# A second copy of the residual for the gathers, and the down biases as bf16 terms inside each job

## The diff under test

`x2` moves to a tile that is also the second half of ring slot 3, and ScalarE writes a copy `x2p` in which the columns of one contraction step lie together; the gathers read it. The residual's load comes later in the queue, and the load of that half of slot 3 comes after the sums have been opened and the copies made. The table of down biases becomes three bf16 terms like the other two, made by GpSimd, and is added inside each job by two matmuls behind the down product. There are two one-hot tiles in place of one, and `half_used` counts the second down half too.

```diff
-        x2 = tile(10, TT)
+        x2 = tile(8, TT)
+        x2p = tile(10, TT)
...
-        brow, brest = WU[:, 4:6, :], WU[:, 6:8, :]
+        brow, brest = WU[:, 4:7, :], WU[:, 7, :]
...
-                        eng.dma_start(brow[rows, 0, :], A["b_gate_e"][0]).then_inc(s["bias_rows_loaded"], 16)
-                        eng.dma_start(brow[rows, 1, :], A["b_up_e"][0]).then_inc(s["bias_rows_loaded"], 16)
+                        for m, name in enumerate(["b_gate_e", "b_up_e", "b_down_e"]):
+                            eng.dma_start(brow[rows, m, :], A[name][0]).then_inc(s["bias_rows_loaded"], 16)
...
                 if i == STREAM.index(("prnn", 1)):
-                    eng.wait_ge(s["head_done"], H)
-                    for t in range(TT):
-                        eng.dma_start(x2[:, t, :], A["x"][0, t * P:(t + 1) * P, :]).then_inc(s["x_again_loaded"], 16)
-                    eng.wait_ge(s["scores_ready"], H)
-                    eng.dma_start(bdrow, A["b_down_e"][0]).then_inc(s["down_biases_loaded"], 16)
                     eng.wait_ge(s["rnn_ready"], 1)
                     expert_load("w_gate_e", 2, 1, slice(1, 2))
                 if i == STREAM.index(("patt", 1)):
                     eng.wait_ge(s["att_ready"], 4)
+                    for t in range(TT):
+                        eng.dma_start(x2[:, t, :], A["x"][0, t * P:(t + 1) * P, :]).then_inc(s["x_again_loaded"], 16)
                     expert_load("w_gate_e", 2, 0, slice(1, 2))
                     expert_load("w_up_e", 3, 0, slice(1, 2))
-                    eng.wait_ge(s["bias_row_terms"], 5)
+                    eng.wait_ge(s["bias_row_terms"], 13)
                     expert_load("w_up_e", 1, 1, slice(0, 1))
-                if i == STREAM.index(("out", 1)):
-                    expert_load("w_up_e", 3, 1, slice(1, 2))
             for q in range(NQ):
                 eng.wait_ge(s["unit_done"], unit("out", 2 * q + 1) + 1)
                 expert_load("w_down_e", 4, q, slice(0, 1))
+            eng.wait_ge(s["sums_opened"], 4)
+            eng.wait_ge(s["residual_copied"], 4)
+            expert_load("w_up_e", 3, 1, slice(1, 2))
...
+                eng.activation(x2p[:, t, c * CH:(c + 1) * CH].rearrange("s (c p) -> s c p", c=KQ),
+                               x2[:, t, c * CH:(c + 1) * CH].rearrange("s (p c) -> s c p", c=KQ), ACT.Copy
+                               ).then_inc(s["residual_copied"], 1)
...
-                    ins = eng.matmul(ps[:, c * P:(c + 1) * P], every_fourth(x2[:, t, q * CH:(q + 1) * CH], c), sel[:, t, :],
+                    ins = eng.matmul(ps[:, c * P:(c + 1) * P], x2p[:, t, q * CH + c * P:q * CH + (c + 1) * P], sel[:, t, :],
...
-            def add_bias(row, ps, done):
-                pair(ps, ohb, bpart[:, row, :], start=False, stop=True).then_inc(job[done], 1)
+            def add_bias(b, row, ps, done, swap=0):
+                pair(ps, ohb[b], bpart[:, row, :], swap=swap, start=False, stop=True).then_inc(job[done], 1)
...
-            eng.wait_ge(s["down_biases_loaded"], 16)
-            for t in range(TT):
-                for h in range(2):
-                    eng.matmul(bank[4 + 2 * t + h][:, :], gateT[:, t * P:(t + 1) * P], bdrow[:, h * CH:(h + 1) * CH],
-                               start=False, stop=True, skip_group_check=True)
...
                 down(it, i, 4, 0, bank[3], 1)
+                add_bias(0, 2, bank[3], "down_done")
                 eng.wait_ge(job["activation_out"], jobs + 2)
                 for q in range(NQ):
                     down(it, i, 5, 1, bank[1], q)
+                add_bias(1, 2, bank[1], "down_done", 1)
```

More of the change, by code:

```diff
@@ L103 @@
 final_norm_loaded
-bias_rows_loaded down_biases_loaded x_again_loaded out_stored
+bias_rows_loaded x_again_loaded residual_copied sums_opened out_stored
 identity_ready constants_ready bias_rows_cleared bias_row_terms triangle_ready job_tiles_cleared
@@ L175, in hybrid_block @@
         ys = [arena[:, 11, 0:512], arena[:, 11, 512:1024]]
-        bdrow = arena[0:NE, 11, D:2 * D]
+        scat = arena[:, 11, D:D + 512].rearrange("p (h t n) -> p h t n", h=2, t=TT)
+        junk = arena[:, 11, D + CH:D + 2 * CH]
         def rt(off, *shape):
@@ L216, in hybrid_block @@
         scv = sc[:, :, :].rearrange("p a n -> p (a n)")
-        bpart = scv[:, 0:D].bitcast(BF16).rearrange("p (m n) -> p m n", m=2)
-        scat = scv[:, D:D + 512].rearrange("p (h t n) -> p h t n", h=2, t=TT)
-        junk = scv[:, D:D + CH]
+        bpart = scv.bitcast(BF16).rearrange("p (m n) -> p m n", m=3)
         tri = wm[:, 0:P]
@@ L226, in hybrid_block @@
         ohj = sp[:, :, :].rearrange("p a n -> p (a n)")[:, 0:JOBS]
-        ohb = pvT[:, 0:JB // 2].bitcast(BF16)
+        ohb = [pvT[:, b * JB // 2:(b + 1) * JB // 2].bitcast(BF16) for b in range(2)]
         edge = [ctx.enter_context(nc.psum_tensor(f"bank{i}", [P, 512], F32)) for i in (0, 1)]
@@ L377, in second_down @@
                 for q in range(NQ):
-                    eng.wait_ge(job["half_used"], it * (10 * BODY) + (10 * i + q + 1))
+                    eng.wait_ge(job["half_used"], it * (12 * BODY) + (12 * i + q + 1))
                     expert_load("w_down_e", pair_slot(i, 5), q, expert)
@@ L385, in next_pair @@
                     for q in range(NQ):
[L386 to L391, removed]
+                        eng.wait_ge(job["half_used"], it * (12 * BODY) + (12 * i + 2 * (x - 5) + q + 1))
                         expert_load(m, pair_slot(i, x), q, expert)
@@ L405, in _ @@
             second_down(more + 1, 0, expert_of(more * (2 * BODY) + (2 * BODY + 1)))
-            eng.wait_ge(job["half_used"], more * (10 * BODY) + (10 * BODY + 3))
+            eng.wait_ge(job["half_used"], more * (12 * BODY) + (12 * BODY + 3))
             eng.dma_start(gfrow, broadcast(A["norm_final_g"], D)).then_inc(s["final_norm_loaded"], 16)
@@ L450, in _ @@
             eng.wait_ge(s["weights_ready"], H)
-            eng.wait_ge(s["bias_rows_loaded"], 16 * 6)
+            eng.wait_ge(s["bias_rows_loaded"], 16 * 9)
             eng.tensor_copy(bpart, brow).then_inc(s["bias_row_terms"], 1)
[L453 to L465, removed]
+            second, third = slice(NE, 2 * NE), slice(2 * NE, 3 * NE)
+            for m in range(3):
+                done = 1 + 4 * m
+                eng.wait_ge(s["bias_row_terms"], done)
+                eng.tensor_tensor(brest[second], brow[second, m, :], bpart[second, m, :], ALU.subtract)
+                eng.tensor_tensor(brest[third], brow[third, m, :], bpart[third, m, :], ALU.subtract
+                                  ).then_inc(s["bias_row_terms"], 1)
+                eng.wait_ge(s["bias_row_terms"], done + 1)
+                eng.tensor_copy(bpart[second, m, :], brest[second])
+                eng.tensor_copy(bpart[third, m, :], brest[third]).then_inc(s["bias_row_terms"], 1)
+                eng.wait_ge(s["bias_row_terms"], done + 2)
+                eng.tensor_tensor(brest[third], brest[third], bpart[third, m, :], ALU.subtract
+                                  ).then_inc(s["bias_row_terms"], 1)
+                eng.wait_ge(s["bias_row_terms"], done + 3)
+                eng.tensor_copy(bpart[third, m, :], brest[third]).then_inc(s["bias_row_terms"], 1)
+            eng.wait_ge(s["bias_row_terms"], 13)
             eng.wait_ge(s["weights_turned"], H)
@@ L866, in _, with expert_onehot @@
                 gated(u)
-            def expert_onehot(n):
-                eng.tensor_scalar(ohb, ones[:, 0:JB], ohj[:, n], None, ALU.mult).then_inc(job["expert_onehot"], 1)
+            def expert_onehot(b, n):
+                eng.tensor_scalar(ohb[b], ones[:, 0:JB], ohj[:, n], None, ALU.mult).then_inc(job["expert_onehot"], 1)
             eng.wait_ge(s["merged"], 4)
-            expert_onehot(slice(0, 1))
+            expert_onehot(0, slice(0, 1))
             def mean_square(t, name, count):
@@ L1035, in one_pair @@
                 up_in(0)
-                expert_onehot(column(1))
+                expert_onehot(1, column(1))
                 eng.wait_ge(job["scatter_turned"], it * BODY + (i + 1))
@@ L1055, in one_pair @@
                 if another:
-                    expert_onehot(column(2))
                     for q in range(NQ):
@@ L1059, in one_pair @@
                         input_in(q, bank[2], job["input_high" if q else "input_low"])
+                        if q == 0:
+                            eng.wait_ge(job["down_done"], n + 1)
+                            expert_onehot(0, column(2))
             with eng.Fori(0, turns) as it:
@@ L1255, in open_sum @@
                 eng.matmul(bank[4 + 2 * t + h][:, :], ident[:, :], x2[:, t, h * CH:(h + 1) * CH],
-                           start=True, stop=True, skip_group_check=True)
+                           start=True, stop=True, skip_group_check=True).then_inc(s["sums_opened"], 1)
             def every_fourth(src, c):
@@ L1286, in _ @@
             eng.wait_ge(s["early_selection"], 1)
+            eng.wait_ge(s["residual_copied"], 3)
```

(18 more changed lines are left out.)

## What the kernel has to compute

```python
merged = gates[..., 0, :] * (y_rnn @ w_proj_rnn[l]) + gates[..., 1, :] * (y_att @ w_proj_att[l])
x = x + merged @ w_out[l]
hf = rms_norm(x, norm_ffn_g[l])
x = x + moe_ffn(hf, ...)
return rms_norm(x, norm_final_g)

# moe_ffn, for the tokens of one expert e
g = xb @ w_gate_e[e] + b_gate_e[e]
u = xb @ w_up_e[e] + b_up_e[e]
g = jnp.minimum(g, SWIGLU_LIMIT)
u = jnp.clip(u, -SWIGLU_LIMIT, SWIGLU_LIMIT)
act = (u + 1.0) * (g * jax.nn.sigmoid(SWIGLU_ALPHA * g))
return act @ w_down_e[e] + b_down_e[e]
# y[token] += slot weight * that row
```

## Where the time went without the edit

| what | us |
|---|---|
| median of three runs | 1268.84 |
| the profiled execution's own time | 1268.12 |
| its span in the trace | 1266.4 |
| TensorE matmul busy | 1226.2 (97%) |
| VectorE / ScalarE / GpSimd busy | 292.4 / 175.1 / 29.6 |
| TensorE on the gathers, 512 passes | 126.2 |
| job table complete on VectorE | at 349.1 |
| mean granted TensorE clock, 350 to 360 us | 0.66 |
| moved by the queues | 452.01 MB, mean 357 GB/s |

### Profiler output for the unedited kernel

The page is one execution under the profiler, slowest core; times in us unless marked ns, Lnnn a source line. Parts: engine busy times, 40 slices in busy tenths (PEclk is TensorE's granted clock), DMA queues, the critical chain, the costliest instruction groups (busy, mean ns, idle before and its releaser), DMA issues.

```text
span 1266.4 us, 13292 instructions
## 1 busy us (share of the span) xinstructions
PE 1226.2 (97%) x5486; PEld 644.0 (51%) x5486; DVE 292.4 (23%) x597; ACT 175.1 (14%) x347; POOL 29.6 (2%) x23
## 2 busy tenths in 40 slices
PE   7999999999999999999999999999999999999996
PEld 6678888885635444453534444353444343443432
DVE  3303657351420202111020211202020211102011
ACT  3033343100100001010000101000000100010102
POOL 1000003300000000000000000000000000000000
PEclk9999999999989999999999999999999999999999
DMA  7645832677389999999999999999999999999994
GB/s 202 219 121 188 321 119 96 235 306 277 122 335 425 426 427 427 428 427 428 428 426 427 427 428 429 427 426 429 427 427 428 428 427 427 427 427 429 427 427 198
DMA packets 55575, 452.01 MB, mean 357 GB/s; under 512 B 7940, under 2 KB 9086, under 8 KB 30942
## 3 DMA queue, kind: packets, MB, share of 16 engines
q1 hardware_dynamic: 55518, 451.16, 86.4%
HBM read 450.08 MB, written 1.06 MB: 356 GB/s over the span
## 4 chain that ended last, share of the span: by engine, by line
PE 77%; DMA 19%; DVE 2%; ACT 1%; issue 1%; SPq 0%; DVEq 0%; ACTq 0%
PE bank L1305 33%; PE bank L1124 14%; PE banks L1265 8%; PE banks L1305 8%; DMA arena<-in_w_down_e 7%; DMA w_gate_sb<-in_w_down_e 7%; PE bank L1132 4%; DMA w_up_sb<-in_w_down_e 3%; PE banks L1438 2%; PE bank L1438 1%; DMA w_down_sb<-in_w_out 1%; DVE arena L860 1%; DMA w_down_sb<-in_w_in 1%; PE bank L1333 1%; PE banks L1333 1%
## 5 line engine op out<-in xcount | busy, mean ns | idle before, releaser
L1305 PE MATMUL bank<-arena 128*64 128x512 f32 x1024 | 228.7, 594 | 4.4 <-DMA arena<-in_w_up_e 4.4
L1124 PE MATMUL bank<-arena,w_down_sb 128*128 128x256 f32 x1024 | 225.6, 381 | 2.2 <-DVE arena L861 1.2
L1124 PEld LDWEIGHTS bank<-arena,w_down_sb 128*128 128x128 f32 x1024 | 194.8, 191 | 30.4 <-DVE arena L861 1.6
L1305 PEld LDWEIGHTS bank<-arena 128*64 128x64 f32 x1024 | 71.5, 137 | 142.8 <-issue 133.6
L1265 PEld LDWEIGHTS banks<-wT,arena 128*128 128x128 f32 x512 | 121.9, 328 | 12.9 <-issue 12.2
L1265 PE MATMUL banks<-wT,arena 128*128 128x128 f32 x512 | 126.2, 400 | 0.0
L1305 PE MATMUL bank<-w_gate_sb,arena 128*64 128x512 f32 x544 | 121.7, 595 | 3.9 <-DMA w_gate_sb<-in_w_down_e 2.4
L1305 PE MATMUL bank<-w_up_sb,arena 128*64 128x512 f32 x512 | 117.7, 609 | 5.1 <-issue 3.7
L1305 PE MATMUL bank<-w_down_sb,arena 128*64 128x512 f32 x480 | 107.1, 594 | 1.1 <-DMA w_down_sb<-in_w_up_e 1.1
L935 DVE TENSOR_TENSOR arena<-banks,g2T 128x512 f32<-128x512 f32 x32 | 22.1, 692 | 306.9 <-PE banks L1265 306.9
L1305 PEld LDWEIGHTS bank<-w_gate_sb,arena 128*64 128x64 f32 x544 | 37.8, 137 | 78.8 <-issue 71.2
(11 more groups left out here) (261 smaller groups left out, 751.0 us busy)
## 6 DMA issues: line engine op xcount, KB each, us to landing
arena<-in_w_gate_e SPq DMA_DIRECT2D x26, 2048.0 KB, 28.7
arena<-in_w_up_e SPq DMA_DIRECT2D x26, 2048.0 KB, 30.0
arena<-in_w_down_e SPq DMA_DIRECT2D x24, 2048.0 KB, 34.9
w_down_sb<-in_w_in SPq DMA_DIRECT2D x14, 2048.0 KB, 8.4
w_gate_sb<-in_w_gate_e SPq DMA_DIRECT2D x14, 2048.0 KB, 36.4
w_up_sb<-in_w_up_e SPq DMA_DIRECT2D x14, 2048.0 KB, 36.6
w_down_sb<-in_w_down_e SPq DMA_DIRECT2D x14, 2048.0 KB, 35.5
w_gate_sb<-in_w_down_e SPq DMA_DIRECT2D x14, 2048.0 KB, 29.6
```

The source lines that it names most:

```text
L1124: ins = eng.matmul(ps[:, n * T:(n + 1) * T], w[:, k, (2 * b + n) * P:(2 * b + n + 1) * P], rhs[:, k, :], start=(k == 0), stop=(k == KC - 1))
L1305: ins = eng.matmul(ps[b * JB:(b + 1) * JB, :], lhsT, w[:, h * CH:(h + 1) * CH], **flags)
```

## Timing with the edit

About level: a run takes 0.24% less time than it did.

| | before | changed |
|---|---|---|
| median, 20 runs each | 1266.64 us | 1264.39 us |
| lowest to highest | 1264.03 to 1269.45 us | 1260.72 to 1266.50 us |
| the profiled execution's own time / span | 1268.12 / 1266.4 us | 1260.72 / 1259.0 us |
| TensorE matmul busy | 1226.2 us | 1173.3 us |

The ratio of the changed kernel to the kernel before is 0.9976, with a 95% interval of 0.9968 to 0.9984: faster by 0.24%, about 3.0 us of 1266.64 (2.0 to 4.1). TensorE lost 53 us of busy time, eighteen times as much as the kernel gained. The three runs known at first gave 1268.84 us for the kernel before; 20 runs give 1266.64.

What follows compares the result with a forecast made beforehand. Transfers were taken to bound the kernel from about 360 us, TensorE's chain before; 2.8 plus 3.5 less 2.4 us put the chain 3.9 us earlier, the stream 4.5, less 0.4 tail: 4.1 us less, 1264.7 us (1261.3 to 1268.0).

Steps and rivals of the forecast that it cites:

- savings inside the loop: Inside the loop: 16 times 2 to 3 us saved by gathers, less 0.8 us a pair for down biases, lost in waits.
- The two first gathers: Ahead of the loop: contiguous columns take 130 to 165 ns a pass instead of 238, saving about 2.8 us together.
- The bias matmuls ahead of the loop: Removing 1.91 + 3.35 us of matmuls gives 3.5 us, as job table and number of turns still hold the loop.
- The megabyte of residual ahead of the w_out chunk: Before the loop: 1 MB loaded ahead of the chunk the chain waits for adds 2.4 us at 427 GB/s.
- The step that failed: TensorE's chain before the loop: first loop contraction starts about 3.9 us earlier, with 2.4 us charged for the delayed w_out chunk.
- From the chain to the stream: Start of the unbroken loads: stream goes on at 355.5 to 356.5 us instead of about 360.5, called 4.5 us earlier.
- The moved half of w_up: Before the loop: its 4.9 us load falls mostly into the transfers' gap at 331 to 343 us, then two down halves.
- The tail: Behind the last load: two bias matmuls after the last down product add 0.4 us.

## Afterwards

### Why the prediction came out as it did

The prediction was 1264.7 us, 4.1 us under the kernel before as first timed, with chance 0.67 for faster by over 0.2%. Measured were 1264.39 us and a ratio of 0.9976 (0.9968 to 0.9984): the right direction, and by the ratio's 3.0 us about three quarters of the forecast gain. The ratio is just past the 0.2% of the likeliest outcome, and its interval, 0.16 to 0.32%, reaches below it. That the time itself is met so closely is partly luck, since the kernel before came out at 1266.64 us over 20 runs and not at 1268.84, and since two errors of the sum nearly offset each other: the gathers gave 1.1 us more than forecast, and a fall of the clock, which the sum didn't have, took 1.7 us.

**Main cause.** The change saved TensorE time ahead of the loop, and that is what the kernel gained; what it saved inside the loop counted for nothing. From about 355 us on, the 16 pairs of jobs are bound by the loads of their weights at 428 GB/s: from the issue of the first load that waits for a slot freed by the loop to the last down product is a stream of 891 us, and it took 891.0 to 891.4 us in seven of eight traces. What counts is how early this load is issued, and that is settled by TensorE's chain ahead of it: in the trace of the changed kernel run again (1263.18 us) it came 88.10 us after the start of the attention projection, in that of the kernel before 91.28 us. Proof by undoing: with the regrouping of the copy taken back alone the kernel took 1.0002 of the time before, with the down biases put back ahead of the loop 0.9994, with the loop's gathers made twice, 54 us more of gather passes, 0.9977 like the changed kernel itself.

Step by step:

- That savings inside the loop would be lost in waits for weights: right. TensorE went from 1226.2 to 1173.3 us busy; its idle time from 900 to 1100 us rose from 6.75 to 19.9 us, at 427 and 428 GB/s. A pair took 52.25 us in place of 55.70: 3.9 us less for gathers, and 0.4 us more for the down biases where 0.8 had been counted.
- The two first gathers, forecast 2.8 us shorter: the mechanism held and the term was too small. They went from 3.81 and 3.92 to 1.87 and 1.97 us, 3.9 us less, 117 to 123 ns a pass where 130 to 165 had been estimated from other transposes; the 512 gather passes went from 126.2 to 64.1 us.
- The bias matmuls ahead of the loop (four with two passes each, called eight in the prediction), forecast to give 3.5 us because the job table and the number of turns still hold the loop: 3.6 to 3.7 us, 5.26 less the 1.64 and 1.54 us that are left. About 1.4 us of it came from a lower clock: the second half of these matmuls took 3.35 us at a granted clock of 0.50 to 0.75, the first half 1.91, up to 350 us at 1.00.
- The megabyte of residual ahead of the w_out chunk, forecast at plus 2.4 us: the wait grew by 2.45 and 2.7 us in the two traces of the changed kernel.
- **The step that failed:** the prediction charged the wait with its own length alone and let the work behind it go on at the old speed, so that the chain was to be 3.9 us shorter; it was 3.2 us. In four of five traces with the long, unfilled wait (for the w_out chunk), the granted clock fell to 0.5 shortly after it, and the two w_out products took 15.5 to 15.7 us in place of 14.00; in the fifth it stayed at 1.00. In the three traces with a short wait or a filled one it stayed at 1.00. That is up to 1.7 us on the chain, so where the clock fell the misplaced megabyte cost about 4.4 us in all and not 2.4. With the residual loaded behind the chunk and nothing else moved, both went, the clock stayed up, and the kernel took 0.9937 of the time before, about 5 us under the changed kernel.
- From the chain to the stream the prediction went from 3.9 us earlier to 4.5 us earlier, and no term gives the 0.6 us. In the traces the issue follows the chain one to one: it comes 5.34 us after the products behind the job table begin, from 353.90 to 359.24 us before and from 346.80 to 352.14 us in the changed kernel. With 3.9 us the forecast gain would have been 3.5.
- The moved half of w_up, forecast to fit into the pause of the transfers: right. It went out at 335 to 338 us, followed by two down halves, and a pause of about 2 us was left ahead of the stream.
- The tail, forecast 0.4 us longer: with the biases ahead of the loop it was 15.44 us, with them inside the jobs 15.6 to 15.7 us, so 0.2 us. In the trace of the kernel before it was 15.74 us, though the biases lie ahead of the loop there too; one gap on ScalarE took 0.34 us in it where the others show 0.04.

The sum with these sizes, from the kernel before to the changed kernel run again: minus 3.9 (gathers), minus 3.7 (biases), plus 2.7 (wait), plus 1.7 (clock) is minus 3.2 us, which is 91.28 less 88.10. The stream was 0.3 us shorter and the tail as long (15.74 and 15.67 us), minus 3.6 us in all; the ratio's minus 3.0 us, between 2.0 and 4.1, agrees. The first profiled execution of the changed kernel was one in which the clock didn't fall, and it had gained 2 us on that of the kernel before ahead of anything that the change touches; that is why the two spans differ by 7.4 us.

Two things stay open: why the stream took 893.24 us in the run with the doubled gathers, and how much of the 1.7 us could be had by keeping TensorE busy in the wait. The filling that was tried ran 1.4 us too long and gave 0.9972 (0.9963 to 0.9981) where the changed kernel gave 0.9977 (0.9968 to 0.9987).

### What to carry to other kernels

When transfers set the pace of a loop, 50 us less on the compute engine are worth nothing there; cut the chain that ends in the issue of the first load of the unbroken stream, and price a change by the moment of that issue. A load put into an ordered queue ahead of one that the chain waits for costs more than its own time if the clock falls behind the wait (here 2.4 us of load cost about 4.4): look at what stands behind it in the queue before moving it. And where two profiles differ by far more than the medians, cut both at marks that the change can't move before explaining anything.

### What the runs showed of the hardware

- An idle TensorE of 2.5 to 2.9 us between full-speed products was followed, in four of five traces, by a granted clock of 0.50 (1.2 of 2.4 GHz) in the first products behind it; it cost 1.5 to 1.7 us. In the fifth, with an idle time of 2.66 us, it stayed at 1.00. In the kernel before, the clock also fell to 0.50, at 350 to 354 us, with no idle time of TensorE in the trace.
- Loading 128 stationary float32 columns took 328 ns with every fourth column and 192 ns with adjoining ones, and the spacing of the passes fell from 238 to about 120 ns.
- A filler matmul of 128x512 in float32 occupies 0.86 us in two passes of 0.43 us where it uses all 128 stationary columns. The 0.22 us a pass of the job products holds for pairs of products with 64 columns each.
- The start varies by up to 2.6 us from one execution to another: the third chunk was issued between 27.29 and 29.91 us in eight traces, at 27.29 and 27.70 us in the two of the changed kernel.
